# Tokens ahead of the modulation weights, transposed on TensorE, and modulation with the weights as the moving operand

**Profiler page.** The page is one execution under the profiler, slowest core; times in us unless marked ns, Lnnn a source line. Parts: engine busy times, 40 slices in busy tenths (PEclk is TensorE's granted clock), DMA queues, the critical chain, the costliest instruction groups (busy, mean ns, idle before and its releaser), DMA issues.

```text
span 433.7 us, 6267 instructions; the slowest of 8 cores (426.4 to 433.7 us)
## 1 busy us (share of the span) xinstructions
PE 405.6 (94%) x2631; PEld 334.3 (77%) x2631; DVE 285.8 (66%) x398; ACT 153.1 (35%) x195; POOL 30.0 (7%) x47
## 2 busy tenths in 40 slices
PE   4997999999999999999999999999987987999992
PEld 2997996999989978999976679999654644565551
DVE  2001030399369979997976966516999777889785
ACT  3000130620010460034535630005656656676660
POOL 0000089100000000000000000000025000000000
PEclk9999899999999999999999999999999999999997
DMA  7999999999999999792799999999999999999910
GB/s 197 327 321 342 338 304 335 340 343 341 341 346 335 308 346 327 216 311 79 212 328 337 348 339 348 270 341 334 326 228 351 334 295 345 342 349 338 342 72 30
DMA packets 20740, 130.18 MB, mean 300 GB/s; under 512 B 2197, under 2 KB 3382, under 8 KB 5960
## 3 DMA queue, kind: packets, MB, share of 16 engines
q1 hardware_dynamic: 20712, 129.78, 91.4%
HBM read 128.90 MB, written 0.87 MB: 299 GB/s over the span
## 4 chain that ended last, share of the span: by engine, by line
PE 56%; DMA 25%; DVE 8%; SPq 5%; ACT 3%; issue 2%; DVEq 0%; ACTq 0%
PE psum L476 26%; PE psum L454 12%; DMA xt<-in_x_tok 5%; DMA ring<-in_w_ffn_in 5%; DMA ring<-in_w_ffn_out 5%; PE psum L641 5%; PE psum L643 5%; PE psum L642 5%; DMA g_dram<-g_sb 5%; DMA ring<-in_w_o 4%; SPq L391 2%; DVE ring_lo L1220 2%; PE psum L523 2%; SPq L380 1%; ACT w_hi L889 1%
## 5 line engine op out<-in xcount | busy, mean ns | idle before, releaser
L1220 DVE TENSOR_TENSOR ring_lo<-ring,w_hi 128x2048 fp32r<-128x2048 f32 (+1 forms) x40 | 88.2, 2217 | 27.0 <-ACT w_hi L889 26.4
L889 ACT ACTIVATE w_hi<-ring 128x2048 fp32r<-128x2048 f32 (+1 forms) x40 | 71.2, 1788 | 61.4 <-DMA ring<-in_w_ffn_in 23.9
L476 PE MATMUL psum<-ho,ring 128*128 128x112 f32 (+1 forms) x640 | 72.5, 275 | 0.1
L476 PEld LDWEIGHTS psum<-ho,ring 128*128 128x128 f32 x640 | 72.0, 192 | 0.4 <-DMA ring<-in_w_o 0.3
L1011 DVE SCALAR_TENSOR_TENSOR modj<-ring,crow 128x1024 f32<-128x1024 f32 x32 | 39.0, 1220 | 8.1 <-DMA ring<-in_w_mod 8.0
L1011 DVE SCALAR_TENSOR_TENSOR ring<-ring,crow 128x1024 f32<-128x1024 f32 x32 | 39.0, 1220 | 0.0
L641 PE MATMUL psum<-w_hi,h_hi 128*80 128x512 f32 x88 | 35.2, 400 | 2.3 <-DVE ring_lo L1220 2.3
L643 PE MATMUL psum<-w_hi,h_lo 128*80 128x512 f32 x88 | 34.7, 394 | 0.0
L642 PE MATMUL psum<-ring_lo,h_hi 128*80 128x512 f32 x88 | 34.6, 393 | 0.0
L476 PEld LDWEIGHTS psum<-csil,ring 128*128 128x128 f32 x256 | 30.2, 200 | 4.6 <-issue 4.6
L476 PE MATMUL psum<-csil,ring 128*128 128x112 f32 x256 | 30.4, 284 | 3.1 <-DMA ring<-in_w_mod 3.1
(11 more groups left out here) (229 smaller groups left out, 606.9 us busy)
## 6 DMA issues: line engine op xcount, KB each, us to landing
ring<-in_w_mod SPq DMA_DIRECT2D x24, 1024.0 KB, 17.0
ring<-in_w_ffn_in SPq DMA_DIRECT2D x22, 1024.0 KB, 23.3
ring<-in_w_ffn_out SPq DMA_DIRECT2D x11, 1024.0 KB, 22.5
ring<-in_w_o SPq DMA_DIRECT2D x8, 1024.0 KB, 20.7
ring<-in_w_wv SPq DMA_DIRECT2D x8, 1024.0 KB, 10.0
ring<-in_w_wa SPq DMA_DIRECT2D x8, 1024.0 KB, 12.5
ring<-in_w_q SPq DMA_DIRECT2D x4, 1024.0 KB, 23.8
ring<-in_w_wkT SPq DMA_DIRECT2D x4, 1024.0 KB, 16.6
```

The costliest lines, as they stand in the source:

```text
L476: ins = mm(out[:, 0:x.shape[1]], w, x, start=n == 0, stop=n == len(pairs) - 1)
L889: A(w_hi[n % NS][:, cols], ring[:, u % RING, cols], ACT.Copy).then_inc(hi_ok, 1)
L1220: V.tensor_tensor(ring_lo[:, slot, cols], ring[:, slot, cols], w_hi[n % NS][:, cols].bitcast(F32), ALU.subtract).then_inc(lo_ok, 1)
```

**Starting point.**

- device time, median of 3: 441.02 us (439.86 to 441.24)
- profiled execution, span of the slowest core (core 3): 433.7 us
- spans of the 8 cores: 426.4 to 433.7 us
- TensorE matmul busy: 405.6 us (94%)
- VectorE / ScalarE / GpSimd busy: 285.8 / 153.1 / 30.0 us
- read from HBM: 128.90 MB, 299 GB/s over the span
- share of the DMA engines, main queue: 91.4%

**Reference program.**

```python
mod = silu(c) @ w_mod + b_mod                 # six vectors of 1024: sh1, sc1, g1, sh2, sc2, g2
h = x * (1 + sc1) + sh1                       # for context tokens with c_ctx, for latent ones with c
q, k, v, o, gt, uf, ga, gb = split(h @ w_in)
h_m = mlstm_bidir(q, k, v, gates, state)      # scans in both directions, per head
y_a = (layer_norm(h_m) * gain * sigmoid(o)) @ w_branch_a
y_b = real(dft over positions and group channels of uf) @ w_branch_b
out = (sigmoid(ga) * y_a + sigmoid(gb) * y_b) @ w_out
x = layer_norm(ALPHA * x + g1 * out)          # then a SwiGLU FFN of the same form with sh2, sc2, g2
```

**Patch.** The tables and the tokens are loaded ahead of the modulation units, and the load of `xT` is gone. TensorE transposes the tokens in forty blocks of 128x128 into three PSUM banks, and ScalarE copies them to `hl` and `hc_ctx`. The position DFT is done in three parts between the modulation units. For the modulation, `csil` of one block of 128 channels (32 columns) is the stationary operand, the weights move through in four pieces of 512 columns, and each piece's result goes to its own 32 partitions of one PSUM bank; the host lays `w_mod` out accordingly. The row result is copied to SBUF, transposed in four blocks and read by VectorE from there. The mod2 code is moved into a function and does the same.

```diff
--- before.py
+++ after.py
@@ -382,17 +384,13 @@
             for g in range(2):
                 sp.dma_start(c2[32 * g:32 * g + 1, :], c_pair[g:g + 1, :]).then_inc(crow_in, 16)
             sp.dma_start(small_sb[:], smalls).then_inc(smalls_in, 16)
-            load_units(0, 6)
-            sp.dma_start(xo[:], x_own).then_inc(xo_in, 16)
-            load_units(6, 8)
             rows_end_at = table_at["e_c"][1]
             sp.dma_start(table_sb[:, 0:rows_end_at], tables[:, 0:rows_end_at]).then_inc(tables_in, 16)
             for s in range(ST):
                 sp.dma_start(xt[:, s, :], x_tok[s]).then_inc(xt_in[s], 16)
-            load_units(8, 11)
-            sp.dma_start(hl[:], xT[:, :, 0:NL]).then_inc(xT_in, 16)
-            sp.dma_start(hc_ctx[:], xT[:, :, NL:NT]).then_inc(xT_in, 16)
-            load_units(11, 16)
+            load_units(0, 5)
+            sp.dma_start(xo[:], x_own).then_inc(xo_in, 16)
+            load_units(5, 16)
             first_ffn = UNIT["ffn_in", 0]
             load_units(16, UNIT["o", 7])
             sp.dma_start(table_sb[:, rows_end_at:table_w], tables[:, rows_end_at:table_w]).then_inc(tables_in, 16)
@@ -489,29 +487,57 @@
             ins.then_inc(c_done, 1)
 
 
+            pe.wait_ge(tables_in, 16)
+            for n in range(2 * ST):
+                x_s, x_half = divmod(n, 2)
+                if x_half == 0:
+                    pe.wait_ge(xt_in[x_s], 16)
+                if n >= 3:
+                    pe.wait_ge(xT_ok, n - 2)
+                for j in range(4):
+                    k = 4 * x_half + j
+                    ins = nc.tensor.transpose(psum[:, 4 + n % 3, j * P:(j + 1) * P], xt[:, x_s, k * P:(k + 1) * P], ident)
+                ins.then_inc(xT_done, 1)
+            lat2 = lambda ap: ap.rearrange("p (f t) -> p f t", f=2)[:, :, 0:TL]
+            ctx2 = lambda ap: ap.rearrange("p (f t) -> p f t", f=2)[:, :, TL:T]
+            def positions(first, end):
+                for k in range(first, end):
+                    out = psum[:, BANK_POS[k // 3], (k % 3) * 2 * T:(k % 3 + 1) * 2 * T]
+                    group(lat2(out), [(xt[:, s, k * P:(k + 1) * P], e_l[:, s, :]) for s in range(LT)])
+                    ins = group(ctx2(out), [(xt[:, LT, k * P:(k + 1) * P], e_c)])
+                ins.then_inc(pos_done, 1)
+            def mod_rows(first, end):
+                for i in range(first, end):
+                    w = unit("mod", i)
+                    for j in range(4):
+                        rows = slice(32 * j, 32 * j + 32)
+                        ins = mm(psum[rows, 7, :], csil[:, i, 0:32], w[:, j * 512:(j + 1) * 512], start=i == 0,
+                                 stop=i == MOD1 - 1)
+                    ins.then_inc(unit_done, 1)
+            pe.wait_ge(crow_ok, 1)
+            positions(0, 3)
             pe.wait_ge(csil_ok, 1)
             pe.wait_ge(pad_ok, 1)
-            for i in range(MOD1):
-                two_tiles("mod", i, [psum[:, 7, 2 * n:2 * n + TP] for n in (2 * i, 2 * i + 1)], lambda k: csil[:, k, :])
-
-
-            pe.wait_ge(tables_in, 16)
-            pe.wait_ge(crow_ok, 1)
-            lat2 = lambda ap: ap.rearrange("p (f t) -> p f t", f=2)[:, :, 0:TL]
-            ctx2 = lambda ap: ap.rearrange("p (f t) -> p f t", f=2)[:, :, TL:T]
-            for s in range(ST):
-                pe.wait_ge(xt_in[s], 16)
-            for k in range(KD):
-                out = psum[:, BANK_POS[k // 3], (k % 3) * 2 * T:(k % 3 + 1) * 2 * T]
-                group(lat2(out), [(xt[:, s, k * P:(k + 1) * P], e_l[:, s, :]) for s in range(LT)])
-                ins = group(ctx2(out), [(xt[:, LT, k * P:(k + 1) * P], e_c)])
-                if k in (2, 5, 7):
-                    ins.then_inc(pos_done, 1)
-            pe.wait_ge(ones_ok, 1)
+            mod_rows(0, 2)
+            positions(3, 6)
+            mod_rows(2, 5)
+            positions(6, 8)
             row = psum[:, 3, 0:2 * T]
             group(lat2(row), [(ones[:], e_l[:, s, :]) for s in range(LT)])
             group(ctx2(row), [(ones[:], e_c)]).then_inc(pos_done, 1)
-
+            mod_rows(5, MOD1)
+            pe.wait_ge(mod_row_ok, 1)
+            for c in range(4):
+                ins = nc.tensor.transpose(psum[:, 7, c * P:(c + 1) * P], mod_row[:, c * P:(c + 1) * P], ident)
+            ins.then_inc(modT_done, 1)
+            pe.wait_ge(xT_ok, 2 * ST)
             pe.wait_ge(ho_ok, 2)
             for i in range(H):
                 two_tiles("q", i, half((4, 5), i), lambda k: wide(ho, k))
@@ -777,12 +803,22 @@
             act.wait_ge(c_done, 1)
             A(crow[:].rearrange("p g d -> p (g d)"), psum[:, 0:4, :].rearrange("p b n -> p (b n)"), ACT.Silu).then_inc(crow_ok, 1)
 
+            for n in range(2 * ST):
+                x_s, x_half = divmod(n, 2)
+                act.wait_ge(xT_done, n + 1)
+                k4 = slice(4 * x_half, 4 * x_half + 4)
+                out = hl[:, k4, x_s * P:(x_s + 1) * P] if x_s < LT else hc_ctx[:, k4, :]
+                A(out, blocks(4 + n % 3, 4, P), ACT.Copy).then_inc(xT_ok, 1)
             for b, (a, e) in enumerate(((0, 3), (3, 6), (6, 8))):
                 act.wait_ge(pos_done, b + 1)
                 A(xe[:, a:e, :, :].rearrange("p k f t -> p k (f t)"), blocks(BANK_POS[b], e - a, 2 * T), ACT.Copy).then_inc(xe_read, 1)
 
+            act.wait_ge(unit_done, USED["mod", MOD1 - 1])
+            A(mod_row[:], psum[:, 7, :], ACT.Copy).then_inc(mod_row_ok, 1)
             act.wait_ge(mod_ok, 2)
-            act.wait_ge(xT_in, 32)
+            act.wait_ge(xT_ok, 2 * ST)
             for k in range(KD):
                 A(hc_ctx[:, k, :], hc_ctx[:, k, :], ACT.Identity, bias=mod[:, k, 1:2],
                   scale=mod[:, KD + k, 1:2]).then_inc(hc_ok, 1)
@@ -975,9 +1011,26 @@
 
             wide = lambda ap, g: ap.broadcast_to([P, KD, (TL, TC)[g]])
 
-            v.wait_ge(unit_done, USED["mod", 7])
-            V.tensor_tensor(mod[:, 0:2 * KD, :], psum[:, 7, 0:4 * KD].rearrange("p (n g) -> p n g", g=2),
-                            sml("bmod")[:, 0:2 * KD].unsqueeze(2).broadcast_to([P, 2 * KD, 2]), ALU.add).then_inc(mod_ok, 1)
...
+            v.wait_ge(modT_done, 1)
+            across = lambda ap: ap.rearrange("p (j c) -> p c j", j=4)
+            V.tensor_tensor(mod[:, 0:2 * KD, :].rearrange("p (j c) g -> p c j g", j=4),
+                            psum[:, 7, :].rearrange("p (c j x) -> p c j x", c=4, j=4)[:, :, :, 0:2],
+                            across(sml("bmod")[:, 0:2 * KD]).unsqueeze(3).broadcast_to([P, 4, 4, 2]), ALU.add).then_inc(mod_ok, 1)
             v.wait_ge(mod_ok, 1)
             V.tensor_scalar(mod[:, KD:2 * KD, :], mod[:, KD:2 * KD, :], 1.0, None, ALU.add).then_inc(mod_ok, 1)
             v.wait_ge(mod_ok, 2)
@@ -1384,7 +1424,7 @@
     wout = a["w_out"][0].reshape(KD, P, 2, HALF).transpose(2, 0, 1, 3).reshape(WOUT, 4, P, HALF)
     w_mod = a["w_mod"][0]
     shared = {
-        "mod": in_pairs(head_blocks(w_mod[:, 0:2 * D])),
+        "mod": w_mod[:, 0:2 * D].reshape(MOD1, P, UW),
         "mod2": w_mod[:, 2 * D:].T.reshape(-1, 2, P, D).transpose(0, 2, 1, 3).reshape(-1, P, UW), "wf": in_pairs(head_blocks(wf)),
         "wb": in_pairs(head_blocks(a["w_branch_b"][0])), "ga": in_pairs(head_blocks(wga)),
         "gb": in_pairs(head_blocks(wgb)), "wout": wout.transpose(0, 2, 1, 3).reshape(WOUT, P, UW),
...
```

More of the change, by code:

```diff
@@ L120, in starts, with build @@
     return out, at
-def build(nc, units, tables, smalls, x_tok, xT, x_own, x_rows, c_pair, ln_rows, y_out, new_C, new_n, new_m):
+def build(nc, units, tables, smalls, x_tok, x_own, x_rows, c_pair, ln_rows, y_out, new_C, new_n, new_m):
     ctx = ExitStack()
@@ L219, in build @@
         assert c_ut[0] <= ut_at + 4 * KD * H * T
+        mod_row = at("mod_row", [P, 512], [og_at])
         qs = at("qs", [P, 2, KQ, H, TL], [xe_at])
@@ L315, in build @@
         g2_dram = nc.dram_tensor("g2_dram", [2, KD, P], F32, kind="Internal").ap()
-        smalls_in, tables_in, xT_in, xo_in, crow_in = (
-            sem(n) for n in ("smalls_in", "tables_in", "xT_in", "xo_in", "crow_in"))
+        smalls_in, tables_in, xo_in, crow_in = (
+            sem(n) for n in ("smalls_in", "tables_in", "xo_in", "crow_in"))
+        xT_done, xT_ok, mod_row_ok, modT_done = sem("xT_done"), sem("xT_ok"), sem("mod_row_ok"), sem("modT_done")
         c_done = sem("c_done")
@@ L976, in _, with row_dots @@
             wide = lambda ap, g: ap.broadcast_to([P, KD, (TL, TC)[g]])
-            v.wait_ge(unit_done, USED["mod", 7])
-            V.tensor_tensor(mod[:, 0:2 * KD, :], psum[:, 7, 0:4 * KD].rearrange("p (n g) -> p n g", g=2),
-                            sml("bmod")[:, 0:2 * KD].unsqueeze(2).broadcast_to([P, 2 * KD, 2]), ALU.add).then_inc(mod_ok, 1)
+            def row_dots(name, i, at_n, before, scratch, used):
+                u = UNIT[name, i]
+                v.wait_ge(unit_in[u % RING], 16 * (u // RING + 1))
+                for r in range(2):
+                    w = ring[:, u % RING, r * D:(r + 1) * D]
```

(17 more changed lines are left out.)

**Effect.** New time over old: 0.9866, so faster.

The changed kernel takes 434.84 us (433.21 to 435.5, 4 runs) where the kernel before takes 440.55 us: a ratio of 0.9866 [0.9837, 0.9894], 5.7 us less. In a later session (chip B of the experiments) it took 430.74 us beside 437.27 us, a ratio of 0.9848 [0.9818, 0.9878].

The account below looks back on a forecast made before the run. Up to q, TensorE's work and the transfers were taken as two close limits, relieved by 6 to 7 us and about 8 us. The smaller, 6.5 us, should come through: 435 us forecast against 440.55 us before, range 431 to 442 us.

Parts of the forecast that it names:

- The work behind the last landing shrinks, so q starts near 48 us: Ahead of q: after the last modulation unit lands near 43 us, 4 to 6 us of work remain instead of 11.7 us.
- That this is 6 to 7 us earlier: Start of the q stage: near 48 us instead of 54.65 us, a gain of 6 to 7 us.
- The strips (the four pieces of the weights, each with 32 partitions of the result) overlap, or hide at half of 28 us: Modulation: 32 matmuls of 512 columns take 28 us one after another; at half of that they hide behind the landing.
- One after another they would make the kernel slower, q near 58 us: Modulation, strongest contrary case: four strips in series take 28 us, q near 58 us, kernel 444 us; chance of slower 0.16.
- The forty token transposes cost 5 to 11 us, mostly while tokens and first units land: TensorE's front: forty new transposes add 5 to 11 us, mostly during the landing of tokens and first units.
- The o unit lands about 8 us earlier, since 2.6 MB are gone: Transfers ahead of the o unit: without the 2.6 MB transposed copy, at 325 GB/s, it lands about 8 us earlier.
- The smaller of the two, 6.5 us, comes through: Whole kernel: of the earlier q start (6 to 7 us) and earlier o unit (about 8 us), the smaller, 6.5 us, remains.
- The transfers have room later: Transfers after the front: a share of 0.65 at 186 to 204 us leaves room, so the 6.5 us should come through.

**Why the prediction was right, and where its steps were off.**

The main cause of the measured gain is that two limits ahead of the o units (the units of `w_o`, the last weights that TensorE had to wait for ahead of the zT units, the product with `w_branch_b`) were relieved at once, TensorE's own work and the transfers, and either alone gave a third. With the front moved but the transposed tokens loaded as before, the kernel took 435.53 us beside 437.27 us, 1.9 us less by the ratio of 0.9956; with that load removed from the kernel before and its front left alone, 434.09 us beside 436.19 us, 2.1 us less; with both, 430.74 us beside 437.27 us, 6.5 us less, and 5.7 us in the first comparison (434.84 us beside 440.55 us). The load was removed alone on another chip than the other two; no chip had all four.

- *The work behind the last landing shrinks, so q starts near 48 us.* Held. The last modulation unit landed at 41.84 us in the profiled core, and one unit's strips, one eviction, four transposes and the shift and scale took 5.3 us of the 4 to 6 estimated. The median core started q at 48.25 us. With only the DFT put back behind the modulation, q started at a median of 55.0 us and the time was that of the kernel before (436.19 us both).
- *That this is 6 to 7 us earlier.* Too large for most cores. The prediction took 54.65 us from the slowest core of the trace before; its median core started q at 52.4 us, so the median moved by 4.2 us, and 7.5 us is only the distance between the two profiled cores. TensorE was not back to back in that slowest core, as the prediction had it: it stood 2.98 us for the last tokens, and the DFT behind that took 10.72 us, at a granted clock of 0.66 in its first 5 us, where six of the eight cores took 9.09 us after waits of 0.4 to 1.6 us.
- *The strips (the four pieces of the weights, each with 32 partitions of the result) overlap, or hide at half of 28 us.* This was assumed without a row, and the trace bore it out: eight passes take 1.06 us, and 3.51 us when the same four pieces go to one set of 112 columns. The Trainium skill, TensorEngine Tiling (Array Packing), Key Properties, says that different tiles can execute weight loads and matmuls in parallel; the trace agrees, with 3.3 times. The Trainium skill, TensorE: Matmul & The Clock Gate, Measured speedup vs the span model, gives 2.38 times for three strips of 32 columns; here it is four strips.
- *One after another they would make the kernel slower, q near 58 us.* Held as a mechanism: with one strip q started at a median of 57.6 us and the kernel took 442.06 us, 5.7 us more than before by the ratio of 1.013; the prediction said 3 us more, for it measured the delay from that late core again.
- *The forty token transposes cost 5 to 11 us, mostly while tokens and first units land.* Held: they took 7.3 us of TensorE's time in the profiled core, between 8.7 and 16.6 us of the span.
- *The o unit lands about 8 us earlier, since 2.6 MB are gone.* Held: the last o unit of the median core landed at 109.0 us where it had landed at 116.35 us, and at 107.1 us instead of 116.0 us on the second chip. In the kernel before six of eight cores wait for it, 1.0 to 2.9 us (all eight on the second chip, 0.5 to 2.2 us); in the changed kernel none does; and with the load put back seven of eight wait again, though q had started at a median of 47.4 us.
- *The smaller of the two, 6.5 us, comes through.* That both count held, the terms did not. At the zT units the lead of the median core was 4.6 us (171.36 before, 166.72 after), and 4.2 us on the second chip. Two terms were missing and nearly cancel. The q stage ran at half of the full granted clock at first and took 16.0 to 17.6 us instead of 14.5, so TensorE came to the last o unit only 2.4 us earlier (112.5 instead of 114.9 us, median). And the wait for that unit went, with the slower unit that followed it in three of the six waiting cores; the prediction had no wait there, since it read the landing off one of the two cores in which TensorE came to the unit just as it landed.
- *The transfers have room later.* Held for the stretch that was read: their share at 186 to 204 us fell from 0.65 to 0.42, and in the median core TensorE's last work ended 4.0 us earlier in both pairs of traces. It did not hold to the end in every core: in the slowest core of the changed kernel's first trace TensorE waited 14.3 us from 285 us on, with FFN weight transfers of 25 to 27 us in the chain that ended last, and its span was that of the kernel before (433.6 and 433.7 us).

What stays open is the rest. The lead at zT is 4.2 us on the second chip and the median times differ by 6.5 us; the two profiled executions there differ by 3.4 us of span (432.3 and 428.9). Some 2 to 3 us of the gain are in timed runs of the kernel before that no trace shows. That 435 us was forecast and 434.84 us came is thus in part luck: the median core gained 4.2 us at its front where 6 to 7 us were summed, and the slowest core's time fell by more than the traces account for.

**What to carry to other kernels.**

Where the loads and an engine's own work finish together, find out what is left to do behind the last landing, and move what needs other data (here a DFT of 12 us) into the waits ahead of it; but check the next landing too, for relief of one limit alone gave 2 of 6 us. Look also at the pause that the move leaves: here TensorE stands still for 2.40 us between the last transposes and q, and q takes 1.5 to 3.1 us longer behind it; keeping a part of the DFT for that pause is a next step that no run here tried. A product with two useful columns need not take its weights as the stationary operand: with the weights moving and four strips of 32 columns, 30.4 us of TensorE time became 8.4 us in the profiled core, with one copy and four transposes more. Read a stage's start in all cores before taking a step from it; the slowest core's 54.65 us was 2.2 us off the median.

**What the hardware showed that was not expected.**

- A short pause of TensorE can lower the granted clock of what follows. In the changed kernel TensorE stood still for 2.40 us ahead of q, and q began at 0.50 (1.2 of 2.4 GHz) for its first 6 us in the profiled core; q took 16.0 to 17.6 us in all eight cores. The waits for loads further ahead are not needed for it: with the four pieces in one strip TensorE was busy without a gap at 1.00 from 45 to 55.6 us, and behind the same pause q again began at 0.50 in the profiled core and took 16.1 to 17.4 us in seven of eight cores (14.49 us in the other). Where q followed the DFT without a pause it took 14.5 to 14.8 us in every core of four traces.
- Strips that wait for each unit can run at the lower clock themselves: with the DFT put back behind them, and so nothing between the units, the granted clock was 0.50 from 20 to 42.5 us and a unit took 1.93 us instead of 1.06.
- A wait can cost more than its length. In the kernel before, one core waited 2.18 us for an o unit; that unit then took 5.43 us, with the granted clock at 0.55 at first, where another run's took 3.80 us after a wait of 1.27 us. The length of the wait does not decide it alone: after 2.93 us another core's unit took 3.80 us, at 1.00.
- A transpose of an fp32 block of 128x128 stands as one instruction in the trace, where a matmul stands as two: eight took 1.09 us at best, and all forty 7.3 us in the profiled core.
- The kernel before took 440.55, 436.19 and 437.27 us in three sessions, up to 4.4 us apart and most of what the change is worth, so only comparisons within one session count.
